# Down projection of a decoder layer: column halves of one strip on the two halves of the array, the residual multiplied into the same bank, the last norm's moments exchanged

## The chip, the cores and the metric

The kernel runs on the 8 cores of one Trainium2 chip. Each core computes 64 of the 512 tokens of one decoder layer; the cores don't talk to each other. The time is device microseconds of the slowest core. Before the change it is 340.31 us, the median of 3 runs (339.88 to 341.18).

## The reference, cut to what matters

The layer is a hybrid of attention heads, a cross-attention into 256 memory tokens, and a gated MLP with a causal convolution of width 3. Each of the three adds its input times alpha and is followed by a layer norm. The change lies in the third:

```python
def conv_glu_ffn(x, w_up, conv_w, conv_b, w_down):
    u = x @ w_up                                   # 1024 -> 2 * 2816
    u = lax.conv_general_dilated(u, conv_w, ...) + conv_b
    g, val = jnp.split(u, 2, axis=-1)
    return (jax.nn.gelu(g) * val) @ w_down         # 2816 -> 1024

x = layer_norm(ALPHA * x + conv_glu_ffn(x, ...), ln3_g[l], ln3_b[l])   # ALPHA = 2 ** 0.25
```

The norm is over the 1024 columns of each token: mean, variance, 1 / sqrt(variance + 1e-5), gain and bias. All values are 32-bit floats.

## The kernel before, in words

The weights come from HBM as a stream of units (`UNITS`), each 128 partitions by 1024 floats (512 KB), in the order in which they are used. SyncE issues all their loads (`load`), each into a slot of a ring; a load waits until the unit that had its slot before is used.

Most weights are split on chip into a high part (ScalarE rounds it, `round_strip`) and a low part (VectorE subtracts, `split_low`), and one product is three passes of TensorE over the parts. The "native" units are multiplied as they are, in full 32-bit floats: a quarter of the up units (`up_native`), and all 22 down units.

The MLP runs in 11 groups (`GROUPS`), each of 256 gate and 256 value columns. Group i on TensorE: four up units into `UP_BANKS`; after the second of them, `turn_up(i - 1)` turns the results of the group before with 4 transposes, so that ScalarE (`first_taps`, `gelus`) and VectorE (`convolve`, `gate`) can make two tiles of gated activations (`gated`, 128 features by 64 tokens each; it lies in `mem_q_flat`); and from i = 3 on (`DOWN_LAG`), `down_pair` multiplies the two down strips of group i - 3. The last three groups' down strips, 6 of the 22, come after the loop.

A down strip is 128 features by 1024 output columns, and the 64 tokens fill only half of the array's 128 columns. So `down_pair(i, h)` gives strip i to the array's left half (PSUM partitions 0 to 63) and strip i + 1 to the right half (partitions 64 to 127), for output columns 512h to 512h + 511, into bank 4 for h = 0 and bank 5 for h = 1. In the end each bank holds two partial sums, one above the other, of the same outputs, and they are added on VectorE.

The residual is the third norm's input. It lies with features on the partitions (`x1`, in `tab_rows`), so in group 0 TensorE turns it with 8 transposes (line 1123) into banks 2 and 3, and ScalarE copies it to `x2_tok` (line 1426), 64 partitions by 1024. `turn_up(0)` and `turn_up(1)`, which write to these banks, wait for the copies (`res_evac`).

At the end VectorE, per half h: alpha times residual plus the left sum (line 1860), plus the right sum (1862), statistics (`bn_stats`, 1863); then `bn_aggr` (1865), `find_rstd` on ScalarE (1277, 1278), subtract the mean and multiply by the gain (1868), multiply by 1 / sqrt and add the bias (1872, in two halves), and SyncE stores each half (594). All of these are on 64 partitions.

## Time and profile before

| | |
|---|---|
| median of 3 runs | 340.31 us (339.88 to 341.18) |
| profiled execution | 337.79 us |
| its span, slowest core (core 0) | 336.0 us |
| spans of the 8 cores | 329.7 to 336.0 us |
| TensorE busy | 312.0 us (93%) |
| VectorE busy | 204.7 us (61%) |
| ScalarE busy | 169.2 us (50%) |
| moved by DMA | 74.91 MB, mean 223 GB/s |

The profile is of one execution. Times in it count from the first instruction of the core shown, which is core 0 unless another is named. PE is TensorE's multiplying, PEld its weight loading, DVE is VectorE, ACT is ScalarE, POOL is GpSimd, SP is SyncE; an engine's name with a q is its instruction queue. The chain of waits follows the work that ended last backward from the end.

### The profile page before, as it was taken

To read this page: it belongs to the slowest core of one execution; us is meant where nothing else is said; L and a number is where in the kernel's file an instruction comes from. 1 tells how busy PE (TensorE), PEld (TensorE's weight loads), DVE (VectorE), ACT (ScalarE), POOL (GpSimd) and SP (SyncE) were. 2 spreads that over 40 slices of the span, in tenths; PEclk is the share of its full clock that TensorE was granted. 3 is DMA by queue.
4 is the path that set the end of the run, shared out by engine and by line. 5 is a ranking of instruction groups with operands and counts; after the bars stand their busy time and mean duration, and the time that the engine had idled before them with its cause. 6 is when DMAs were issued, how large, how long until landed. Compare 5 with 4: busy or idle time off the path is not lost.

```text
span 336.0 us, 4719 instructions; the slowest of 8 cores (329.7 to 336.0 us)
## 1 busy us (share of the span) xinstructions
PE 312.0 (93%) x1703; PEld 211.5 (63%) x1703; DVE 204.7 (61%) x420; ACT 169.2 (50%) x311; POOL 33.8 (10%) x23
## 2 busy tenths in 40 slices
PE   6799999979998999969899999899999999999980
PEld 5677778556776777636579999776555444444420
DVE  2841332866879457597723448778779666655246
ACT  3643222854465244583215557573698666653240
POOL 0049600890000000000000000000000000000000
PEclk9999999999999999996999999999999999999997
DMA  6999967484200032579999930999999999999001
GB/s 163 316 283 358 334 218 215 150 268 184 64 0 2 0 125 65 197 238 296 317 320 303 332 130 15 322 314 327 336 310 352 308 331 350 340 323 371 7 3 31
DMA packets 21094, 74.91 MB, mean 223 GB/s; under 512 B 2373, under 2 KB 2501, under 8 KB 20685
## 3 DMA queue, kind: packets, MB, share of 16 engines
q1 hardware_dynamic: 20618, 71.43, 64.9%
q10 hardware_dynamic: 453, 3.17, 3.2%
q8 instruction: 14, 0.23, 0.3%
q14 instruction: 9, 0.07, 0.1%
HBM read 74.32 MB, written 0.27 MB: 222 GB/s over the span
## 4 chain that ended last, share of the span: by engine, by line
PE 68%; DMA 11%; DVE 11%; issue 5%; ACT 3%; SPq 0%; DVEq 0%; ACTq 0%
PE ps L671 13%; PE ps L689 12%; DMA prob_rows<-stream 9%; PE ps L732 9%; PE ps L1079 7%; DVE w_lo L1461 4%; PE ps L938 4%; PE ps L1063 3%; PE ps L1105 3%; PE ps L998 3%; PE ps L949 2%; PE ps L770 2%; DMA x_raw<-x_window 2%; PE ps L982 2%; PE ps L810 1%
## 5 line engine op out<-in xcount | busy, mean ns | idle before, releaser
L1151 ACT ACTIVATE w_hi<-ring 128x1024 fp32r<-128x1024 f32 x42 | 43.5, 1056 | 34.6 <-PE ps L671 13.8
L1461 DVE TENSOR_TENSOR w_lo<-ring,w_hi 128x1024 fp32r<-128x1024 f32 x33 | 43.2, 1330 | 9.1 <-ACT w_hi L1151 8.6
L671 PE MATMUL ps<-x_hi,w_hi 128*128 128x512 f32 x64 | 26.9, 421 | 4.3 <-DVE x_lo L1479 2.8
L671 PE MATMUL ps<-x_lo,w_hi 128*128 128x512 f32 x64 | 26.0, 406 | 0.0
L671 PE MATMUL ps<-x_hi,w_lo 128*128 128x512 f32 x64 | 25.9, 405 | 0.0
L689 PE MATMUL ps<-w_hi,x_hi 128*128 128x512 f32 x64 | 25.9, 404 | 0.0
L689 PE MATMUL ps<-w_lo,x_hi 128*128 128x512 f32 x64 | 25.0, 390 | 0.0
L689 PE MATMUL ps<-w_hi,x_lo 128*128 128x512 f32 x64 | 25.0, 390 | 0.0
L610 POOL TENSOR_TENSOR w_lo<-ring,w_hi 128x1024 fp32r<-128x1024 f32 x9 | 22.5, 2516 | 18.7 <-ACT w_hi L1151 18.7
L1395 ACT ACTIVATE bias_rows<-ps,cols 128x64 f32<-128x64 f32 x44 | 15.0, 402 | 18.3 <-PE ps L1090 18.3
L1228 ACT ACTIVATE prob_rows<-prob_rows,neg_max 66x512 f32<-66x512 f32 x20 | 14.4, 720 | 19.3 <-DVE neg_max L1583 19.3
L1512 DVE TENSOR_TENSOR k_lo<-ps,k_hi 128x512 fp32r<-128x512 f32 x8 | 5.5, 691 | 26.1 <-ACT k_hi L1157 26.1
L671 PEld LDWEIGHTS ps<-x_hi,w_hi 128*128 128x128 f32 x64 | 12.7, 198 | 10.3 <-issue 3.9
L1583 DVE CUSTOM_DVE_ANT_0 prob_rows<-ps,bias_rows 66x512 f32<-66x512 f32 x20 | 13.4, 682 | 6.9 <-issue 6.6
L1105 PE MATMUL ps<-ring,mem_q_flat 128*64 128x512 f32 x56 | 17.2, 602 | 0.0
L1814 DVE SCALAR_TENSOR_TENSOR bias_rows<-ps,cols,bias_rows 128x64 f32<-128x64 f32 x44 | 10.3, 275 | 10.6 <-ACT bias_rows L1395 10.6
L1461 DVE TENSOR_TENSOR w_lo_more<-ring,w_hi_more 128x1024 fp32r<-128x1024 f32 x11 | 13.3, 1218 | 4.7 <-ACT w_hi_more L1151 4.7
L1079 PE MATMUL ps<-w_hi,in_hi 128*66 128x512 f32 x34 | 16.0, 470 | 0.0
L1461 DVE TENSOR_TENSOR w_lo_last<-ring,w_hi_last 128x1024 fp32r<-128x1024 f32 x12 | 14.5, 1219 | 1.6 <-ACT w_hi_last L1151 1.6
L1063 PE MATMUL ps<-ring,tab_rows 128*66 128x512 f32 x32 | 15.3, 602 | 0.0
L689 PEld LDWEIGHTS ps<-w_hi,x_hi 128*128 128x128 f32 x64 | 12.0, 188 | 4.9 <-issue 2.5
L671 PEld LDWEIGHTS ps<-x_hi,w_lo 128*128 128x128 f32 x64 | 12.6, 197 | 2.9
(243 smaller groups left out, 706.1 us busy)
## 6 DMA issues: line engine op xcount, KB each, us to landing
ring<-stream SPq DMA_DIRECT2D x95, 512.0 KB, 11.5
extra<-stream SPq DMA_DIRECT2D x19, 512.0 KB, 13.4
prob_rows<-stream SPq DMA_DIRECT2D x8, 512.0 KB, 14.4
forget_rows<-stream SPq DMA_DIRECT2D x6, 512.0 KB, 15.0
x_raw<-x_window SPq DMA_DIRECT2D x8, 256.0 KB, 7.4
ring<-stream SPq DMA_DIRECT2D x4, 256.0 KB, 7.2
mem_t<-mem_cols ACTq DMA_DIRECT2D x1, 1024.0 KB, 11.3
mem_tok<-mem_rows ACTq DMA_DIRECT2D x1, 1024.0 KB, 15.5
```

The source lines that it names most:

```text
L610: pool.tensor_tensor(part(False, n), slot(u), part(True, n).bitcast(F32), ALU.subtract).then_inc(part_lo_pool, 1)
L671: mm = pe.matmul(ps[:, bank, :], w[:, rows], x[:, k, :], start=(k == 0 and t == 0), stop=(k == KT - 1 and t == 2))
L689: mm = pe.matmul(ps[:, tok, :], x[:, 2 * q + k, ts], w[:, cs], start=(q == 0 and k == 0 and t == 0), stop=(q == 3 and k == 1 and t == 2))
L732: mm = pe.matmul(ps[0:width, banks[h], :], x[:, n, 0:width], w[:, cs], start=(n == 0 and t == 0 and fresh), stop=(n == KT - 1 and t == 2))
L938: mm = pe.matmul(ps[:, MEMQ_BANKS[j % 2], h * NQ:h * NQ + WIDE], slot(u)[:, c:c + P], act_flat[:, f * NQ:f * NQ + WIDE], start=(k == 0), s ...
L1063: mm = pe.matmul(ps[0:NQ, UP_BANKS[i % 2], :], x1[:, k, 0:NQ], slot(u)[:, cs], start=(k == 0), stop=(k == KT - 1))
L1079: mm = pe.matmul(ps[0:NQ, UP_BANKS[i % 2], :], x[:, k, 0:NQ], w[:, cs], start=(k == 0 and t == 0), stop=(k == KT - 1 and t == 2))
L1105: mm = pe.matmul(ps[OWN * j:OWN * (j + 1), DOWN_BANKS[h], :], gated[:, i + j, :], slot(u)[:, cs], start=(i == 0), stop=(i == FT - 2), skip ...
L1151: act.activation(part(True, n), slot(u), ACT.Copy).then_inc(part_hi, 1)
L1228: act.activation(row, row, ACT.Exp, bias=neg_max[:, m:m + 1], scale=-1.0, accum_out=den[:, m:m + 1]).then_inc(exp_done, 1)
L1395: ins = act.activation(conv[:, i % 2, j, :], ps[:, UP_T_BANKS[g][i % 2], j % 2 * NQ + HALO:(j % 2 + 1) * NQ], ACT.Identity, bias=col(COL_C ...
L1461: vec.tensor_tensor(part(False, n), slot(u), part(True, n).bitcast(F32), ALU.subtract)\
```

## The change

The two halves of the array now take the two column halves of one strip: `down(i)` multiplies strip i's columns 0 to 511 into partitions 0 to 63 of bank 4, and its columns 512 to 1023 into partitions 64 to 127 of the same bank, both with the same activations as weights. Each half of the bank ends as a full sum, and the whole output lies on 128 partitions by 512. Each strip has its own waits, and gives its slot back alone.

The residual is no longer turned and copied. `keep_residual` multiplies `x1` by alpha times the identity (made once by GpSimd) into bank 4, as the first sums of the accumulation.

The last norm runs on 128 partitions by 512. A token's two halves lie 64 partitions apart, so each has the moments of 512 columns; TensorE multiplies the moments by two 64-column slices of the identity, which swaps them, and VectorE combines the two (mean: half the sum; variance: half the sum plus a quarter of the squared difference of the means). The stores are two halves of 64 partitions, one issued by SyncE and one by ScalarE. The gain and bias load has the same bytes, laid out for 128 partitions.

```diff
-RES_BANKS = [2, 3]
-DOWN_BANKS = [4, 5]
+DOWN_BANK = 4
+SWAP_BANK = 5
...
+        y_halves = mem_t[:, 0:2, :].rearrange("p a b -> p (a b)")
+        gain_rows = mem_tok[:, 0, :].rearrange("p (a b) -> p a b", a=2)
...
         @block.sync
-            for h in range(2):
-                sp.wait_ge(last_out, h + 1)
-                sp.dma_start(out[:, 512 * h:512 * (h + 1)], y_tok[:, 512 * h:512 * (h + 1)]).then_inc(stored, 16)
+            sp.wait_ge(last_out, 1)
+            sp.dma_start(out[:, 0:512], y_halves[0:OWN, :]).then_inc(stored, 16)
             sp.wait_ge(stored, 32)
...
         @block.gpsimd
+            pool.wait_ge(ident_made, 1)
+            pool.tensor_scalar(scaled_ident[:, :], ident[:, :], ALPHA, 1.0, ALU.mult, ALU.mult).then_inc(scaled_made, 1)
...
             def turn_up(i):
-                if i < 2:
-                    pe.wait_ge(res_evac, i + 1)
...
-            def down_pair(i, h):
-                cs = slice(512 * h, 512 * (h + 1))
-                for j in range(2):
-                    u = UNIT_AT["down", i + j]
-                    if h == 0:
-                        pe.wait_ge(slot_loaded[SLOT[u]], 16 * LOADS[u])
-                        pe.wait_ge(gate_made, i // 2 + 1)
-                    mm = pe.matmul(ps[OWN * j:OWN * (j + 1), DOWN_BANKS[h], :], gated[:, i + j, :], slot(u)[:, cs],
-                                   start=(i == 0), stop=(i == FT - 2), skip_group_check=True)
+            def keep_residual():
+                pe.wait_ge(scaled_made, 1)
+                for k in range(KT // 2):
+                    for h in range(2):
+                        pe.matmul(ps[OWN * h:OWN * (h + 1), DOWN_BANK, k * P:(k + 1) * P], x1[:, KT // 2 * h + k, HALO:NQ],
+                                  scaled_ident[:, :], start=(k == 0), stop=False, skip_group_check=True)
+            def down(i):
+                u = UNIT_AT["down", i]
+                pe.wait_ge(slot_loaded[SLOT[u]], 16 * LOADS[u])
+                pe.wait_ge(gate_made, i // 2 + 1)
+                for h in range(2):
+                    mm = pe.matmul(ps[OWN * h:OWN * (h + 1), DOWN_BANK, :], gated[:, i, :],
+                                   slot(u)[:, 512 * h:512 * (h + 1)], start=False, stop=(i == FT - 1),
+                                   skip_group_check=True)
...
+            down(FT - 1).then_inc(down_summed, 1)
+            pe.wait_ge(ln_var[2], 1)
             for h in range(2):
-                down_pair(FT - 2, h).then_inc(down_summed, 1)
+                mm = pe.matmul(ps[OWN * h:OWN * (h + 1), SWAP_BANK, 0:2], ident[:, OWN * (1 - h):OWN * (2 - h)],
+                               half_moments, start=True, stop=True, skip_group_check=True)
+            mm.then_inc(moments_swapped, 1)
...
         @block.scalar
-                    act.wait_ge(res_turned, 1)
-                    for h in range(2):
-                        act.activation(x2_tok[:, 512 * h:512 * (h + 1)], ps[0:OWN, RES_BANKS[h], :], ACT.Copy)\
-                            .then_inc(res_evac, 1)
...
-            find_rstd(2, OWN)
+            act.wait_ge(ln_var[2], 2)
+            chain(act.activation(last_ln, last_var, ACT.Ln, bias=eps[:, :]))
+            act.activation(last_rstd, last_ln, ACT.Exp, scale=-0.5).then_inc(ln_rstd, 1)
+            act.wait_ge(last_out, 1)
+            act.dma_start(out[:, 512:], y_halves[OWN:, :]).then_inc(stored, 16)
...
         @block.vector
-            for h in range(2):
-                cs = slice(512 * h, 512 * (h + 1))
-                vec.wait_ge(down_summed, h + 1)
-                chain(vec.scalar_tensor_tensor(y_tok[:, cs], x2_tok[:, cs], ALPHA, ps[0:OWN, DOWN_BANKS[h], :], ALU.mult,
-                                               ALU.add))
-                chain(vec.tensor_tensor(y_tok[:, cs], y_tok[:, cs], ps[OWN:2 * OWN, DOWN_BANKS[h], :], ALU.add))
-                vec.bn_stats(stats[0:OWN, h, :], y_tok[:, cs]).then_inc(ln_stats[2], 1)
...
+            vec.wait_ge(down_summed, 1)
+            chain(vec.bn_stats(half_stats, ps[:, DOWN_BANK, :]))
+            vec.bn_aggr(half_moments, half_stats).then_inc(ln_var[2], 1)
+            vec.wait_ge(moments_swapped, 1)
+            other = ps[:, SWAP_BANK, 0:2]
+            chain(vec.tensor_tensor(apart, half_moments[:, 0:1], other[:, 0:1], ALU.subtract))
+            chain(vec.tensor_tensor(moment_sums, half_moments, other, ALU.add))
+            chain(vec.scalar_tensor_tensor(apart, apart, 0.25, apart, ALU.mult, ALU.mult))
+            vec.scalar_tensor_tensor(last_var, moment_sums[:, 1:2], 0.5, apart, ALU.mult, ALU.add).then_inc(ln_var[2], 1)
+            chain(vec.tensor_scalar(last_mean, moment_sums[:, 0:1], 0.5, None, ALU.mult))
             vec.wait_ge(last_gains_loaded, 16)
-            chain(vec.scalar_tensor_tensor(y_tok, y_tok, mean_var[0:OWN, 0:1], gain_rows[:, 0, :], ALU.subtract, ALU.mult))
+            chain(vec.scalar_tensor_tensor(y_halves, ps[:, DOWN_BANK, :], last_mean, gain_rows[:, 0, :], ALU.subtract,
+                                           ALU.mult))
             vec.wait_ge(ln_rstd, 2)
...
+            vec.scalar_tensor_tensor(y_halves, y_halves, last_rstd, gain_rows[:, 1, :], ALU.mult, ALU.add)\
+               .then_inc(last_out, 1)
```

TensorE's instructions at the end of the program, before: `ring` and `forget_rows` are slots of the weight stream, `mem_q_flat` the gated activations, `tab_rows` the up results that `turn_up` turns.

```order
L1105 MATMUL ps<-ring,mem_q_flat 64x512 [waits gate_made,slot_loaded5]
L1105 MATMUL ps<-forget_rows,mem_q_flat 64x512 [waits gate_made,slot_loaded19]
L1105 MATMUL ps<-ring,mem_q_flat 64x512
L1105 MATMUL ps<-forget_rows,mem_q_flat 64x512
L1105 MATMUL ps<-ring,mem_q_flat 64x512 [waits gate_made,slot_loaded7]
L1105 MATMUL ps<-ring,mem_q_flat 64x512 [waits gate_made,slot_loaded4]
L1105 MATMUL ps<-ring,mem_q_flat 64x512 x2
L291 UNCONDITIONAL_BRANCH
```

The same place now, where `last_small` holds the moments and `ident` the identity:

```order
L1113 MATMUL ps<-ring,mem_q_flat 64x512 [waits gate_made,slot_loaded5]
L1113 MATMUL ps<-ring,mem_q_flat 64x512
L1113 MATMUL ps<-forget_rows,mem_q_flat 64x512 [waits gate_made,slot_loaded19]
L1113 MATMUL ps<-forget_rows,mem_q_flat 64x512
L1113 MATMUL ps<-ring,mem_q_flat 64x512 [waits gate_made,slot_loaded7]
L1113 MATMUL ps<-ring,mem_q_flat 64x512
L1113 MATMUL ps<-ring,mem_q_flat 64x512 [waits gate_made,slot_loaded4]
L1113 MATMUL ps<-ring,mem_q_flat 64x512
L1143 MATMUL ps<-last_small,ident 64x2 [waits ln_var2]
L1143 MATMUL ps<-last_small,ident 64x2
L291 UNCONDITIONAL_BRANCH
```

As many matmuls of strips as before stand there, now one strip after the other, each pair with one wait ahead of it in place of two waits inside the first of two pairs; behind them come the two that exchange the moments. VectorE's last instructions, before (`den` holds the small columns, `mem_t` the residual and the output, `mem_tok` gain and bias):

```order
L1860 SCALAR_TENSOR_TENSOR mem_t<-mem_t,ps 64x512 [waits down_summed,res_evac]
L1862 TENSOR_TENSOR mem_t<-mem_t,ps 64x512 [waits vec_step]
L1863 BN_STATS den<-mem_t 64x6 [waits vec_step]
L1860 SCALAR_TENSOR_TENSOR mem_t<-mem_t,ps 64x512 [waits down_summed]
L1862 TENSOR_TENSOR mem_t<-mem_t,ps 64x512 [waits vec_step]
L1863 BN_STATS den<-mem_t 64x6 [waits vec_step]
L1865 BN_AGGR den<-den 64x2 [waits ln_stats2]
L1868 SCALAR_TENSOR_TENSOR mem_t<-mem_t,den,mem_tok 64x1024 [waits last_gains_loaded,ln_var2]
L1872 SCALAR_TENSOR_TENSOR mem_t<-mem_t,den,mem_tok 64x512 [waits ln_rstd,vec_step]
L1872 SCALAR_TENSOR_TENSOR mem_t<-mem_t,den,mem_tok 64x512
```

And now:

```order
L1867 BN_STATS last_small<-ps 128x6 [waits down_summed]
L1868 BN_AGGR last_small<-last_small 128x2 [waits vec_step]
L1872 TENSOR_TENSOR last_small<-last_small,ps 128x1 [waits moments_swapped]
L1873 TENSOR_TENSOR last_small<-last_small,ps 128x2 [waits vec_step]
L1874 SCALAR_TENSOR_TENSOR last_small<-last_small 128x1 [waits vec_step]
L1875 SCALAR_TENSOR_TENSOR last_small<-last_small 128x1 [waits vec_step]
L1876 TENSOR_SCALAR last_small<-last_small 128x1
L1878 SCALAR_TENSOR_TENSOR mem_t<-ps,last_small,mem_tok 128x512 [waits last_gains_loaded,vec_step]
L1881 SCALAR_TENSOR_TENSOR mem_t<-mem_t,last_small,mem_tok 128x512 [waits ln_rstd,vec_step]
```

Nine wide instructions and one narrow one became three wide ones and six narrow ones.

## Rows read from the trace of the kernel before

**Rows 1.** Busy time of PE, PEld, DVE, ACT, POOL; then TensorE's granted clock, DMA.
```profile
240.00:326.00 86.00, 85.67 (x369) 39.87 (x369) 52.69 (x128) 53.34 (x98) 0.00 (x0) 1.00 0.83 277
326.00:336.00 10.00, 0.74 (x4) 0.00 (x0) 6.99 (x10) 0.50 (x2) 0.00 (x0) 0.77 0.12 26
```

**Rows 2.** Timeline of ScalarE: the residual's copies; TensorE's one wait in the groups.
```profile
244.69 1.06 ACT L1426 ACTIVATE mem_t<-ps 64x512 f32<-64x512 f32 x2
...
299.65 0.47 PE L1090 MATMUL ps<-ident,tab_rows 66*128 66x66 f32 x4 [0.33 <-ACT tab_rows L1386]
```

**Rows 3.** Timeline of VectorE and ScalarE at the end: start, duration, engine, line.
```profile
326.00 0.68 DVE L1860 SCALAR_TENSOR_TENSOR mem_t<-mem_t,ps 64x512 f32<-64x512 f32 x1 [1.43 <-PE ps L1105]
326.71 0.69 DVE L1862 TENSOR_TENSOR mem_t<-mem_t,ps 64x512 f32<-64x512 f32 x1
327.44 0.69 DVE L1863 BATCH_NORM_STATS2 den<-mem_t 64x6 f32<-64x512 f32 x1
...
330.31 0.20 DVE L1865 BATCH_NORM_AGGREGATE den<-den 64x2 f32<-64x12 f32 x1
330.55 0.29 ACT L1277 ACTIVATE den<-den,eps 64x1 f32<-64x1 f32 x1 [5.50 <-DVE den L1865]
330.55 1.28 DVE L1868 SCALAR_TENSOR_TENSOR mem_t<-mem_t,den,mem_tok 64x1024 f32<-64x1024 f32 x1
330.88 0.20 ACT L1278 ACTIVATE den<-den 64x1 f32<-64x1 f32 x1
331.86 1.41 DVE L1872 SCALAR_TENSOR_TENSOR mem_t<-mem_t,den,mem_tok 64x512 f32<-64x512 f32 x2
```

**Rows 4.** The stores' line: durations of issue, starts, time to landing.
```profile
L594 SPq DMA_DIRECT2D out<-mem_t x2: 512/528/545, 332.6 to 333.3; - x2
...
DMA to landing us min/median/max: 2.3/2.3/2.3
```

**Rows 5.** Timeline of TensorE: one down step, and the last multiplications.
```profile
318.78 0.39 PE L1079 MATMUL ps<-w_hi,in_lo 128*66 128x512 f32 x1
319.10 0.64 PE L1105 MATMUL ps<-ring,mem_q_flat 128*64 128x512 f32 x1
319.10 0.64 PE L1105 MATMUL ps<-extra,mem_q_flat 128*64 128x512 f32 x1
319.58 0.59 PE L1105 MATMUL ps<-ring,mem_q_flat 128*64 128x512 f32 x1
...
325.27 1.04 PE L1105 MATMUL ps<-ring,mem_q_flat 128*64 128x512 f32 x4
325.70 1.04 PE L1105 MATMUL ps<-ring,mem_q_flat 128*64 128x512 f32 x4
```

**Rows 6.** Groups by form: VectorE on 128 partitions out of PSUM.
```profile
L1512 DVE TENSOR_TENSOR k_lo<-ps,k_hi 128x512 fp32r<-128x512 f32 x8 | 5.5, 691 | 26.1 <-ACT k_hi L1157 26.1
```

**Rows 7.** Timeline: from a small matmul to VectorE, and from VectorE to TensorE.
```profile
169.14 0.28 PE L886 MATMUL ps<-rstd_diag,lift 66*68 66x66 f32 x2
...
169.46 0.22 DVE L1685 TENSOR_TENSOR mix<-ps,cols 68x66 f32<-68x66 f32 x1 [2.64 <-PE ps L886]
...
234.21 1.52 DVE L1796 TENSOR_SCALAR bias_rows<-ps,den 66x512 f32<-66x512 f32 x2 [0.60 <-ACT den L1278]
...
235.79 0.46 PE L867 MATMUL ps<-ident,bias_rows 66*128 66x66 f32 x4 [0.25 <-DVE bias_rows L1796]
```

**Rows 8.** Timeline: two narrow VectorE instructions, one after the other.
```profile
21.17 0.16 DVE L1505 TENSOR_TENSOR lam_s<-lam_s 128x1 f32<-128x1 f32 x1 [0.27 <-ACT lam_s L1191]
21.36 0.15 DVE L1506 TENSOR_SCALAR lam_s<-lam_s 128x1 f32<-128x1 f32 x1
```

**Rows 9.** Timeline of TensorE: the warm-up of 9 matmuls, the residual's transposes.
```profile
232.48 2.17 PE L697 MATMUL ps<-ident 128*128 128x128 f32 x18
...
242.23 1.04 PE L1123 MATMUL ps<-ident,tab_rows 128*64 128x128 f32 x8
243.10 1.45 PE L1063 MATMUL ps<-ring,tab_rows 128*66 128x512 f32 x3
```

More of the change, by code:

```diff
@@ L390, in build_layer @@
         x1_rows = bias_rows[0:NX, D:2 * D]
-        x2_tok = mem_t[0:OWN, 0:4, :].rearrange("p a b -> p (a b)")
-        y_tok = mem_t[0:OWN, 4:8, :].rearrange("p a b -> p (a b)")
-        gain_rows = mem_tok[0:OWN, :, :]
+        y_halves = mem_t[:, 0:2, :].rearrange("p a b -> p (a b)")
+        gain_rows = mem_tok[:, 0, :].rearrange("p (a b) -> p a b", a=2)
+        half_stats, half_moments, moment_sums = last_small[:, 0:6], last_small[:, 6:8], last_small[:, 8:10]
+        apart, last_mean, last_var = last_small[:, 10:11], last_small[:, 11:12], last_small[:, 12:13]
+        last_ln, last_rstd = last_small[:, 13:14], last_small[:, 14:15]
         small = den[:, 0:16]
@@ L501, in build_layer @@
         gate_made = sem("gate_made")
-        res_turned = sem("res_turned")
-        res_evac = sem("res_evac")
+        scaled_made = sem("scaled_made")
+        moments_swapped = sem("moments_swapped")
         down_summed = sem("down_summed")
@@ L1120, in _ @@
                 if i == 0:
-                    for k in range(KT):
-                        mm = pe.transpose(ps[0:OWN, RES_BANKS[k // 4], (k % 4) * P:(k % 4 + 1) * P],
-                                          x1[:, k, HALO:NQ], ident[:, :])
-                    mm.then_inc(res_turned, 1)
+                    keep_residual()
                 if i >= DOWN_LAG:
-                    down_pair(2 * (i - DOWN_LAG), 0)
-                    down_pair(2 * (i - DOWN_LAG), 1).then_inc(direct_used, 2)
+                    for j in range(2):
+                        down(2 * (i - DOWN_LAG) + j).then_inc(direct_used, 1)
             turn_up(GROUPS - 1)
-            for i in range(2 * (GROUPS - DOWN_LAG), FT - 2, 2):
-                down_pair(i, 0)
-                down_pair(i, 1).then_inc(direct_used, 2)
+            for i in range(2 * (GROUPS - DOWN_LAG), FT - 1):
+                down(i).then_inc(direct_used, 1)
+            down(FT - 1).then_inc(down_summed, 1)
+            pe.wait_ge(ln_var[2], 1)
             for h in range(2):
-                down_pair(FT - 2, h).then_inc(down_summed, 1)
+                mm = pe.matmul(ps[OWN * h:OWN * (h + 1), SWAP_BANK, 0:2], ident[:, OWN * (1 - h):OWN * (2 - h)],
+                               half_moments, start=True, stop=True, skip_group_check=True)
+            mm.then_inc(moments_swapped, 1)
         @block.scalar
@@ L1854, in _ @@
             gate(GROUPS - 1)
-            vec.wait_ge(res_evac, 2)
-            for h in range(2):
-                cs = slice(512 * h, 512 * (h + 1))
-                vec.wait_ge(down_summed, h + 1)
-                chain(vec.scalar_tensor_tensor(y_tok[:, cs], x2_tok[:, cs], ALPHA, ps[0:OWN, DOWN_BANKS[h], :], ALU.mult,
-                                               ALU.add))
-                chain(vec.tensor_tensor(y_tok[:, cs], y_tok[:, cs], ps[OWN:2 * OWN, DOWN_BANKS[h], :], ALU.add))
-                vec.bn_stats(stats[0:OWN, h, :], y_tok[:, cs]).then_inc(ln_stats[2], 1)
-            vec.wait_ge(ln_stats[2], 2)
-            vec.bn_aggr(mean_var[0:OWN, :], stats[0:OWN, :, :].rearrange("p a b -> p (a b)")).then_inc(ln_var[2], 1)
-            vec.wait_ge(ln_var[2], 1)
+            vec.wait_ge(down_summed, 1)
[8 more added lines that the diff above has]
+            chain(vec.tensor_scalar(last_mean, moment_sums[:, 0:1], 0.5, None, ALU.mult))
             vec.wait_ge(last_gains_loaded, 16)
-            chain(vec.scalar_tensor_tensor(y_tok, y_tok, mean_var[0:OWN, 0:1], gain_rows[:, 0, :], ALU.subtract, ALU.mult))
+            chain(vec.scalar_tensor_tensor(y_halves, ps[:, DOWN_BANK, :], last_mean, gain_rows[:, 0, :], ALU.subtract,
+                                           ALU.mult))
             vec.wait_ge(ln_rstd, 2)
-            for h in range(2):
-                cs = slice(512 * h, 512 * (h + 1))
-                vec.scalar_tensor_tensor(y_tok[:, cs], y_tok[:, cs], rstd_col[0:OWN, 0:1], gain_rows[:, 1, cs], ALU.mult,
-                                         ALU.add).then_inc(last_out, 1)
+            vec.scalar_tensor_tensor(y_halves, y_halves, last_rstd, gain_rows[:, 1, :], ALU.mult, ALU.add)\
+               .then_inc(last_out, 1)
 def build_program(nc):
@@ L1980 @@
         "stream": lay_out_stream(a),
-        "last_norm": np.ascontiguousarray(np.broadcast_to(np.stack([a["ln3_g"][0], a["ln3_b"][0]])[None], (OWN, 2, D))),
+        "last_norm": np.repeat(np.stack([a["ln3_g"][0], a["ln3_b"][0]]).reshape(2, 2, D // 2).transpose(1, 0, 2), OWN, axis=0),
         "mem_rows": np.ascontiguousarray(mem.reshape(MT, P, D).transpose(1, 0, 2)),
```

4 lines of the change are left out of this document (3 added, 1 removed).

## The prediction

> **What bounds the kernel now.** I read three views: the busy table by stretches, for the engine that sets the pace; the timeline of the last 10 us, because most of the edit is there; and TensorE's timeline through one down step and the residual, for what the array pays per instruction.
>
> In the MLP the bound is TensorE: from 240 to 326 us it is busy 85.67 of 86.00 us at the full granted clock, VectorE 52.69, ScalarE 53.34 [rows 1]. The one wait that the trace shows for it in the groups is 0.33 us, on ScalarE's copy of an up result [rows 2]. So what the edit adds to TensorE there is added to the time, and what it takes from ScalarE there is worth next to nothing. From 326 to 336 us TensorE is through (0.74 us busy) and VectorE is busy 6.99 us [rows 1]: the tail is one chain, in which each step waits for the last. VectorE starts at 326.00 and ends at 331.86 + 1.41 = 333.27 [rows 3]; then come the store and the end of the program, 336.0 - 333.27 = 2.73 us, of which 2.3 are issue to landing [rows 4].
>
> **A reading that the sum needs first.** A native 32-bit matmul leaves two records. Line 886 is one matmul in the code and stands as x2 [rows 7], the 9 warm-ups as x18 [rows 9]; a transpose leaves one (8 in the code, x8 [rows 9]). So a pair of down matmuls on the two array halves is two steps of 0.43 us (325.70 - 325.27 [rows 5]), 0.86 us in all. Both halves of a pair start at the same time, 319.10 [rows 5]: they do run side by side.
>
> **Down strips in the loop.** 44 down matmuls before and after, 512 columns each, in 22 pairs side by side, both times into one bank per pair. Only the partner changes: the same strip's other columns, in place of the next strip. 22 pairs by 0.86 us both times: 0. The waits move: two inside the first of two pairs become one ahead of each pair. After a group's first step the next comes at 319.58 - 319.10 = 0.48, not 0.43 [rows 5]; if a wait between pairs costs these 0.05, that is 11 x 0.05 = 0.5 us, if not nothing. I take 0, since all the weights and gates have long arrived. Each strip gives its slot back one pair earlier. SyncE, which has nothing else queued, can then issue a load 0.86 us sooner; as TensorE doesn't wait for loads this is 0.
>
> **Residual.** Removed: 8 transposes, 243.10 - 242.23 = 0.87 us [rows 9]. Added: 8 native matmuls of 128 columns, 16 records, in 8 steps if the halves go side by side. A warm-up record of the same 128 columns takes 2.17 / 18 = 0.12 us [rows 9], a transpose 0.87 / 8 = 0.11. So 8 x 0.11 to 8 x 0.12 = 0.9 us. The array also has to go over to halves and back. Between the last full-width matmul and a group's first pair there are 319.10 - 318.78 = 0.32 us [rows 5], and a single-pass record of 512 columns needs about half of the 0.43 of a step, so about 0.1 each way. Sum 1.1 against 0.87: 0.25 us slower, on the bound. Bounds: not side by side, 16 x 0.12 + 0.2 = 2.1, 1.25 slower; no switch and 0.11 a step, 0.
>
> The Trainium skill (TensorEngine Tiling, "Key Properties") says that changing the tiling mode, and not only the tile, drains TensorE. The trace agrees with its 0.1 us ahead of a pair [rows 5]. By this rule the residual pays two changes that the transposes didn't; without it the edit would cost 0.05 rather than 0.25.
>
> ScalarE loses two copies, 1.06 us [rows 2], and `turn_up(0)` and `turn_up(1)` a wait that isn't seen. ScalarE has over 30 us of idle time in this stretch [rows 1]: 0. Next late there is what was late before, TensorE. What ScalarE gains can at most remove the 0.33 us of [rows 2] on this core. GpSimd makes the scaled identity long ahead: it isn't busy at all from 240 on [rows 1], nothing is queued behind it, and TensorE reads it at about 242. VectorE loses nothing in the loop.
>
> **The tail, step by step, on the clock of this execution.**
> Before, VectorE could start on bank 4 at 326.00, because the last h = 0 pair was done one pair ahead of the last h = 1 pair. Its last record starts at 325.27 and ends 0.59 later, at 325.86; VectorE starts 0.14 after that. Now both halves end with the last pair: 325.70 + 1.04 = 326.74, plus 0.12 (0.03 to 0.14): sums ready at 326.86. That is 0.86 us lost at the start.
> - `bn_stats` from PSUM, 128 x 512. VectorE's time goes by elements per partition, not by partitions: 128 x 512 out of PSUM is 0.691 [rows 6], 64 x 512 0.68 to 0.69 [rows 3]. With the 0.03 to the next start, 0.72: 327.58.
> - `bn_aggr` 0.20 [rows 3]: 327.78.
> - Exchange. VectorE to TensorE: 234.21 + 1.52 = 235.73 to 235.79, 0.06. A small native matmul of two records to its reader: 169.46 - 169.14 = 0.32 [rows 7]. Here there are two, side by side, on an idle array that has to load its weights first: I take 0.06 + 0.44 = 0.50: 328.28. Lower 0.38, upper 0.06 + 2 x 0.32 = 0.70, as the clock granted over the last 10 us is 0.77 and so falls toward the 1.2 GHz level once TensorE idles [rows 1].
> - Four narrow instructions to the variance, one after the other: 21.36 - 21.17 = 0.19 each [rows 8], 0.76: 329.04. Bounds 0.17 and 0.25 each, since two read PSUM (0.22 for line 1685 with 66 elements [rows 7]).
> - The mean 0.19, then subtract and gain from PSUM 0.72: 329.95. Beside it ScalarE's logarithm and exponential, 0.04 + 0.29 + 0.04 + 0.20 [rows 3]: ready at 329.61, hidden. Before, they were hidden under the 1.28 us of line 1868; the cover is thinner now (0.34 us), and enough.
> - Last multiply and add 0.70: 330.65.
>
> Before 333.27, now 330.65: 2.62 us. Three wide steps of 0.7 us stand where there were nine, one of them double; the later start, the exchange and five narrow steps take 2.3 us of that back. The store: before, the first half went out under the last instruction, and only the second counted, issue to landing 2.3. Now both go at once, from two queues, with the same 2.3 each, and twice the bytes at the end: I take 0.1 more, bounds 0 and 0.5 (one issue takes 0.53 [rows 4], if the two don't go side by side).
>
> The Trainium skill (DMA: Bandwidth & Descriptors, "Issuing engines are not separate DMA queues") says that transfers issued by several engines run on the same 16 DMA engines, and that issuing from two saves only the sequencer's time. By it the second queue is worth one issue and no landing; this agrees with leaving the 2.3 us whole.
>
> **Sum**, against the profiled execution: 337.79 (span 336.0 and 1.79 around it) - 2.62 + 0.1 + 0.25 = 335.5, 2.3 us less. The median of the runs shown is 340.31, 2.5 above the profiled execution. The tail and the residual are the same work in every run, so I take off the same 2.3: 338.0 us, 0.68% less. About 0.5% (1.7 us, 338.6) is what a measurement of this kernel can tell from no change.
>
> With all bounds at the good end: 0.25 (residual) + 0.1 (store) + 0.12 (exchange) + 0.1 (narrow) + 0.1 (reader) = 0.7 more gain, 337.3. At the bad end: 1.0 + 0.4 + 0.2 + 0.3 = 1.9 less, 339.9, and the 0.5 of the waits on top, 340.4.
>
> **Rivals.**
> 1. *The small steps cost more.* The residual's short matmuls don't run side by side (1.25 instead of 0.25), or the exchange runs at the lower clock and the stores behind each other (0.2 + 0.4). For: the trace shows no pair as short as 128 columns, and no store with another beside it. Against: the long pairs start together. Either alone makes it 338.6 to 339.0, both 339.6: no change. Typical 339.1.
> 2. *More is gained.* The slowest cores do lose time to loads: ScalarE's copy came 0.33 us late behind them [rows 2], and the removed copies and earlier slots give part back, while the residual's 0.25 fits under such a wait. 338.0 - 0.33 - 0.25 = 337.4, with the good ends of the tail 337.0.
> 3. *The halves of a strip don't go side by side*, since both matmuls now stream from the same slot and load the same activations, and all pairs go to one bank, where before two banks took turns. Each step then takes two: 44 x 0.43 = 18.9 us, 338.0 + 18.9 = 356.9. This decides from 2.3 / 44 = 0.05 us more per step on. For: the trace never shows two halves reading one slot. Against: pairs write one bank side by side [rows 5], and line 1079 adds to one bank at full pace over and over.
> 4. *The edit doesn't do what it says*: the tail is no longer the end because the other core's or another engine's work is. Nothing in the last 10 us is such work (TensorE 0.74, ScalarE 0.50 us [rows 1]); under 0.01.
>
> **How the numbers follow.** Forecast 338.0, own range 337.3 to 338.7: 0.60. Rival 1, 339.1: 0.21. Rival 2, 337.2: 0.14. Rival 3 (whole, 356.9, or some part of it): 0.05. The range 336.7 to 339.7 holds the first, the second and most of the rest. Faster by over 0.5%: the forecast but for 0.06 near its edge, and rival 2: 0.68. Slower: rival 3 and a little of rival 1's bad end: 0.06. Within 0.5%: 0.26.
>
> **What would show it.** The residual line with 16 records in 1.1 us, pairs starting together; down steps still 0.43 apart, groups as long as before; `bn_stats` starting about 0.12 us after the last matmul's end; the exchange at 0.5 us from `bn_aggr`'s end to the first subtraction; ScalarE ready before the gain step ends; VectorE's tail 3.8 us, where it was 7.3; 2.8 us from its end to the span's. It is wrong if down steps are longer than 0.43, if the residual takes over 1.5 us, if VectorE waits for ScalarE, or if the stores land later than 2.8 us after issue.

## The result, and the profile after

The changed kernel took 336.07 us (median of 6 runs, 334.23 to 337.29 but for one of 376.10) where the kernel before took 340.10 (6 runs beside it): a ratio of 0.9895, interval 0.9851 to 0.9939, so 2.1 to 5.1 us less. The forecast was 338.0 (336.7 to 339.7). The direction was right; the time lies 0.6 us under the range. The same kernel was timed three times more against the kernel before: 0.9932 (0.9902 to 0.9962), 0.9898 (0.9856 to 0.9940) and 0.9897 (0.9859 to 0.9935). The four together, each weighed by its interval, give 0.991, give or take 0.002: 3.0 us less, where 2.3 were forecast.

The medians in this document count every run, also one like that of 376.10 us, in which half of the chip ran at a lower granted clock (0.82 to 0.89 against 0.99); ratios and spans leave such runs out, and of the chip that ran `again_after_3`, `folded_2`, `moved_tiles` and `pairs_wait` they use only the four cores of the half that was not slowed.

The tail is where most of the gain is. The changed kernel's timeline of VectorE, ScalarE, TensorE and the stores at the end of its slowest core, core 3 (span 333.1 us; the times are not those of core 0 of the kernel before, only distances compare):

```profile
324.28 1.89 PE L1113 MATMUL ps<-ring,mem_q_flat 128*64 128x512 f32 x8
326.21 0.70 DVE L1867 BATCH_NORM_STATS2 last_small<-ps 128x6 f32<-128x512 f32 x1 [2.49 <-PE ps L1113]
326.94 0.18 DVE L1868 BATCH_NORM_AGGREGATE last_small<-last_small 128x2 f32<-128x6 f32 x1
327.18 0.28 PE L1143 MATMUL ps<-last_small,ident 128*64 128x2 f32 x4 [1.02 <-DVE last_small L1868]
327.51 0.16 DVE L1872 TENSOR_TENSOR last_small<-last_small,ps 128x1 f32<-128x1 f32 x1 [0.39 <-PE ps L1143]
327.70 0.16 DVE L1873 TENSOR_TENSOR last_small<-last_small,ps 128x2 f32<-128x2 f32 x1
327.89 0.16 DVE L1874 SCALAR_TENSOR_TENSOR last_small<-last_small 128x1 f32<-128x1 f32 x1
328.09 0.16 DVE L1875 SCALAR_TENSOR_TENSOR last_small<-last_small 128x1 f32<-128x1 f32 x1
328.16 0.15 DVE L1876 TENSOR_SCALAR last_small<-last_small 128x1 f32<-128x1 f32 x1
328.28 0.29 ACT L1444 ACTIVATE last_small<-last_small,eps 128x1 f32<-128x1 f32 x1 [4.08 <-DVE last_small L1875]
328.34 0.75 DVE L1878 SCALAR_TENSOR_TENSOR mem_t<-ps,last_small,mem_tok 128x512 f32<-128x512 f32 x1
328.61 0.20 ACT L1445 ACTIVATE last_small<-last_small 128x1 f32<-128x1 f32 x1
329.13 0.75 DVE L1881 SCALAR_TENSOR_TENSOR mem_t<-mem_t,last_small,mem_tok 128x512 f32<-128x512 f32 x1
329.91 0.55 SPq L597 DMA_DIRECT2D out<-mem_t  x1
329.91 0.58 ACTq L1447 DMA_DIRECT2D out<-mem_t  x1
```

VectorE is through 329.88 - 326.21 = 3.67 us after its start, where it was 7.27 [rows 3]. The exchange takes 327.51 - 327.12 = 0.39 us from one VectorE instruction's end to the next one's start. ScalarE is ready at 328.81, before the gain step ends at 329.09. From the last step of down matmuls (its record starts at 326.17 - 0.59 = 325.58) to the end of the span there are 7.5 us, where there were 9.8: 336.0 - 326.15, and 326.15 is 325.70 + 1.04 - 0.59, the start of the last record [rows 5]. Over all cores of four profiled kernels with the old tail and seven with the new one, this distance is 9.82 us (9.76 to 9.87) and 7.49 us (7.43 to 7.68): the tail's gain is 2.3 us, and to within 0.3 us it is the same on every core.

The stores, from the same kernel's DMA view (last column: us from issue to landing):

```profile
out<-mem_t SPq DMA_DIRECT2D x1, 128.0 KB, 2.5
out<-mem_t ACTq DMA_DIRECT2D x1, 128.0 KB, 2.8
```

Before, each of the two landed in 2.3 [rows 4]; of two side by side the later takes 2.8.

TensorE around the residual and in a down step, the same kernel and core:

```profile
240.21 0.39 PE L1084 MATMUL ps<-w_hi,in_lo 128*66 128x512 f32 x1
240.53 1.09 PE L1104 MATMUL ps<-scaled_ident,tab_rows 128*64 128x128 f32 x16
241.55 1.93 PE L1068 MATMUL ps<-ring,tab_rows 128*66 128x512 f32 x4
...
318.21 0.39 PE L1084 MATMUL ps<-w_hi,in_lo 128*66 128x512 f32 x1
318.53 1.08 PE L1113 MATMUL ps<-ring,mem_q_flat 128*64 128x512 f32 x4
319.44 1.03 PE L1113 MATMUL ps<-extra,mem_q_flat 128*64 128x512 f32 x4
```

The residual has the 16 records that were forecast, the two halves side by side: the next instruction starts 1.34 us after the last full-width one, of which 0.23 are that one's own, so 1.11 us against 0.87 before [rows 9]. A strip's four records start together in twos and take 0.91 us behind a change of mode and 0.86 otherwise. The halves of one strip go side by side as the two strips did [rows 5].

In the MLP TensorE is still the engine with almost no idle time, here 1.08 us; the two stretches of the changed kernel's core 3, in the columns of [rows 1]:

```profile
240.00:326.00 86.00, 84.92 (x371) 38.63 (x369) 51.58 (x126) 50.35 (x94) 0.00 (x0) 1.00 0.83 272
326.00:333.00 7.00, 0.45 (x6) 0.20 (x4) 3.08 (x9) 0.50 (x2) 0.00 (x0) 0.69 0.15 37
```

And its one wait in the groups is the one of [rows 2], longer on this core, from the changed kernel's view of waits (engine, line, waited for: us in total, times, longest):

```profile
PE ps L1093 <- ACT tab_rows L1396: 1.1, 1, 1.1
```

Around it, from the timeline of the same core:

```profile
297.47 1.06 ACT L1161 ACTIVATE w_hi_last<-prob_rows 128x1024 fp32r<-128x1024 f32 x1 [4.53 <-DMA prob_rows<-stream]
298.43 0.67 ACT L1396 ACTIVATE tab_rows<-ps,cols 66x512 f32<-66x512 f32 x1
299.15 0.46 PE L1093 MATMUL ps<-ident,tab_rows 66*128 66x66 f32 x4 [1.06 <-ACT tab_rows L1396]
```

This wait is the thread that the experiments follow. TensorE has no up results to turn, because ScalarE's copy (line 1396) stands in its queue behind a rounding (line 1161), for which ScalarE had waited 4.53 us until the weights landed. How long TensorE's wait is differs from core to core and from run to run.

### The profile page after: what moved, and what is told of

Read it like the earlier page. It is cut to its first block, busy times and chain, and to the rows that moved or that the text cites. A ratio compares the mean times of both kernels' runs of the same rounds, so it can differ in the third digit from the quotient of the medians.

```text
span 333.1 us, 4738 instructions; the slowest of 8 cores (329.3 to 333.1 us)
## 1 busy us (share of the span) xinstructions
PE 310.9 (93%) x1715; PEld 210.1 (63%) x1715; DVE 198.5 (60%) x419; ACT 168.0 (50%) x309; POOL 31.7 (10%) x24
## 4 chain that ended last, share of the span: by engine, by line
PE 66%; DMA 15%; DVE 7%; issue 4%; SPq 3%; ACT 3%; POOL 1%; DVEq 0%; ACTq 0%
PE ps L694 12%; PE ps L737 12%; DMA prob_rows<-stream 10%; PE ps L676 8%; PE ps L1084 7%; DMA tab_rows<-tables 5%; PE ps L943 4%; PE ps L1068 3%; PE ps L1113 3%; PE ps L1003 3%; PE ps L954 2%; DVE w_lo L1471 2%; PE ps L775 2%; PE ps L987 2%; PE ps L790 1%
## 5 line engine op out<-in xcount | busy, mean ns | idle before, releaser
L1471 DVE TENSOR_TENSOR w_lo<-ring,w_hi 128x1024 fp32r<-128x1024 f32 x33 | 40.9, 1262 | 9.8 <-ACT w_hi L1161 9.2
L613 POOL TENSOR_TENSOR w_lo<-ring,w_hi 128x1024 fp32r<-128x1024 f32 x9 | 21.4, 2397 | 25.0 <-ACT w_hi L1161 25.0
L1824 DVE SCALAR_TENSOR_TENSOR bias_rows<-ps,cols,bias_rows 128x64 f32<-128x64 f32 x44 | 10.3, 275 | 9.9 <-ACT bias_rows L1405 9.9
L676 PEld LDWEIGHTS ps<-x_lo,w_hi 128*128 128x128 f32 x64 | 12.6, 197 | 2.5
```

Of the source, the lines that this page charges most:

```text
L613: pool.tensor_tensor(part(False, n), slot(u), part(True, n).bitcast(F32), ALU.subtract).then_inc(part_lo_pool, 1)
L676: mm = pe.matmul(ps[:, bank, :], w[:, rows], x[:, k, :], start=(k == 0 and t == 0), stop=(k == KT - 1 and t == 2))
L1471: vec.tensor_tensor(part(False, n), slot(u), part(True, n).bitcast(F32), ALU.subtract)\
```

## The experiments

Two theories stood after the first timing. **Tail only:** the traced parts are all there is, 2.3 us from the tail, less what the residual costs. **Loads too:** something in the change also shortens the waits for loads, and the slowest core, which sets the time, gains more than its tail.

### Is it more than the traced parts?

The changed kernel again, unchanged.

> The changed kernel once more, unchanged. It measured 4.0 us less than before in the medians, with an interval of 2.1 to 5.1 us on the ratio; the parts seen in the two traces give 2.2 us (tail 2.37 less from the last down step's start to the end, MLP 0.2 more). Theory 1, tail only: the effect is 2.2 us and the rest is which runs had cores held up by loads: ratio 0.993 to 0.994. Theory 2, fewer or shorter waits for loads as well: 3.5 to 4 us, ratio 0.988 to 0.990.

Measured 334.29 against 337.14 us: 0.9932 (0.9902 to 0.9962). Beside it the kernel before against itself.

> The kernel before against itself, to see how far two medians of the same kernel stand apart. Both theories: ratio 1.000. If it is off by 0.3% or more, the 1.7 us that were forecast too little can't be told from chance; if within 0.1%, they can.

Measured 337.04 against 337.14 us, 1.0007 (0.9980 to 1.0033). The two medians lie within the 0.1% that was named, but the interval is 0.3% either way: one timing of the changed kernel can't tell 2.3 from 3.5 us. Three further timings of the changed kernel, of which two gave ratios:

> The changed kernel a third time. Theory 1 (the effect is what the two traces show in parts, 2.35 us in the tail less 0.2 to 0.3 in the residual, 2.1): ratio 0.9937, between 0.992 and 0.995. Theory 2 (a further 1.5 us in the waits for loads, as the first timing of 4.0 us says): 0.989. With the two timings that stand, 0.9895 and 0.9932, a third near 0.993 settles on theory 1.

Measured 334.12 against 337.67: 0.9898 (0.9856 to 0.9940). Not the 0.993 that would have settled on tail only.

> The changed kernel a fifth time, on a chip where both dies run alike. If the effect on the time is the traced parts alone, ratio 0.993 to 0.994; if the slowest cores gain 0.6 us more, as on the undisturbed die of the last chip (mean over its cores 2.15 us less, its slowest core 3.5 us less), 0.990 to 0.992.

Measured 333.67 against 337.89: 0.9897 (0.9859 to 0.9935).

Each run lists the spans of its 8 cores, and these say more than its time. The table has the means over 112 runs with the old tail (the kernel before, `again_before`, `no_copies`, `wide_gains`) and 55 with the new one (`again_after`, `again_after_2`, `again_after_4`, `copies_back`, `narrow_gains`, `twos`, `one_queue`). The variants among them are told below, and none stood apart from its kind. The first timing is left out, as the spans of the kernel before were not listed beside it; its five runs have a mean of 333.8 us for the slowest core, more than the 55 of the later timings.

| span, mean over the runs | old | new | less |
|---|---|---|---|
| fastest core of a run | 330.15 | 328.47 | 1.7 us |
| mean of the 8 cores | 332.31 | 330.06 | 2.2 us |
| slowest core of a run | 335.19 | 332.25 | 2.9 us |

The uncertainty of the last row's difference is 0.2 us. So the average core gains what the traced parts give, the fastest less, and the slowest, which is the time, more.

Where the slowest core is slow can be read from the traces. In the profiled executions of these four old and eight new kernels (the first trace of the changed kernel is one), the slowest core of an execution is 3.2 and 2.5 us above the mean of its 8 cores. Of that, 2.5 and 1.85 us have arisen before the first up matmul of the MLP, 0.7 and 0.7 in the MLP, and nothing in the tail. The core that the prediction was worked out on, the slowest of its trace, reached the MLP 3.7 us behind the mean and lost only 0.1 us more in it. So most of what makes a core the slowest lies ahead of the MLP, in a part that the change leaves nearly as it was, and by these few executions the smaller distance of the new kernels arises there too.

### ScalarE's two copies

Put back into the changed kernel, and taken from the kernel before:

```diff
+                    act.wait_ge(res_turned, 1)
+                    for h in range(2):
+                        act.activation(mem_t[0:OWN, 4 + 2 * h:6 + 2 * h, :]..., ps[OWN * h:OWN * (h + 1), DOWN_BANK, :],
+                                       ACT.Copy).then_inc(res_evac, 1)
...
+                if i < 2:
+                    pe.wait_ge(res_evac, i + 1)
```

> The changed kernel with ScalarE's two residual-sized copies (64 x 512 out of PSUM, about 1.06 us) put back in group 0, and turn_up(0) and turn_up(1) waiting for them; the copied values are not used. Theory 1: ScalarE has the time, same as the changed kernel within 0.1%. Theory 2 (ScalarE's lost copies let the weights be rounded, and so slots come free and loads start, earlier): 1 to 1.8 us slower than the changed kernel.

> The kernel before without ScalarE's two copies of the residual and without the waits on them; the residual is so left out of the third norm's input. Theory 1: same as before, ratio 1.000. Theory 2: 1 to 1.8 us faster, ratio about 0.996.

The copies are there (`copies_back`, ScalarE's groups by form):

```profile
L1441 ACT ACTIVATE mem_t<-ps 64x512 f32<-64x512 f32 x2 | 1.2, 588 | 0.0
```

Measured: `copies_back` 333.70 against 337.14, 0.9909 (0.9867 to 0.9950), if anything quicker than the changed kernel beside it; `no_copies` 337.12 against 337.14, 1.0000 (0.9973 to 1.0027). ScalarE's 1.2 us are worth nothing that these intervals of 0.3 to 0.4% can show, and the theory that its time was the further gain (1 to 1.8 us) falls.

### The gain load, and the release of slots

Two other parts of the change touch the loads: the gain and bias come onto 128 partitions, and strips give their slots back one by one.

```diff
-            act.dma_start(gain_rows, last_norm).then_inc(last_gains_loaded, 16)
+            act.dma_start(mem_tok[:, 0, :].rearrange("p (a b) -> p a b", a=2), last_norm).then_inc(last_gains_loaded, 16)
```

> The kernel before with one part of the change alone: the last norm's gain and bias (512 KB) are loaded onto 128 partitions instead of 64. The tail still reads them as before, so it reads wrong gains; its instructions are the same. Over all runs the change took 1.6 us from a run's fastest core, but 2.5 to 3.3 us from its slowest, and this load landed after 8.5 instead of 9.8 us. Theory A (the load on 64 partitions holds up the weight loads at the start of the MLP): 0.7 to 1 us faster than before on the slowest core, distance from the fastest to the slowest core down from 5 toward 4 us, ratio 0.997. Theory B (the strips' slots come free one pair earlier) and theory C (chance): ratio 1.000.

> The changed kernel with the gain and bias load laid on 64 partitions as before (the norm then reads wrong gains, by the same instructions). Theory A: 0.7 to 1 us slower than the changed kernel, ratio to before 0.9937, distance from fastest to slowest core back to 5 us. Theories B and C: as the changed kernel, 0.991, distance 4 us.

```diff
-                    for j in range(2):
-                        down(2 * (i - DOWN_LAG) + j).then_inc(direct_used, 1)
+                    down(2 * (i - DOWN_LAG))
+                    down(2 * (i - DOWN_LAG) + 1).then_inc(direct_used, 2)
```

> The changed kernel with the down strips' slots in the loop given back two at a time, after the second strip, as before. Theory B: 0.7 to 1 us slower than the changed kernel, ratio 0.9937, distance from fastest to slowest core 5 us. Theories A and C: as the changed kernel, 0.991.

Here are the loads in the DMA views of `narrow_gains` (64 partitions) and then `wide_gains` (128):

```profile
mem_tok<-last_norm ACTq DMA_DIRECT2D x1, 512.0 KB, 10.3
```

```profile
mem_tok<-last_norm ACTq DMA_DIRECT2D x1, 512.0 KB, 8.3
```

The load's own time follows its width: over the slowest cores of 12 traces it lands after 9.2 to 10.3 us on 64 partitions and 8.1 to 9.2 us on 128. The time doesn't follow it: `wide_gains` 0.9998 (0.9963 to 1.0033), `narrow_gains` 0.9917 (0.9884 to 0.9950), `twos` 0.9895 (0.9863 to 0.9927). The slowest core's mean is 335.1 with the wide load and the old tail, and 332.5 and 331.9 in the other two. Both theories fall: each had asked for 0.7 to 1 us on the slowest core.

### The order of waits, and the place of the tiles

`pairs_wait` is `twos`, and the first strip of each two also waits for the second one's load; `moved_tiles` is the kernel before with the change's new tiles and GpSimd's one instruction.

> The changed kernel in which the first strip of each two waits for both strips' loads, and both slots are given back together: every wait of the pairs before is back, only the halves' partners differ. If the further 0.6 us on the slowest core comes from the second strip being needed and given back 0.86 us apart from the first, the slowest core's mean goes from 332.3 to 332.9 or more and the fastest stays at 328.5; if not, 332.3 as the others.

> The kernel before with nothing of the change but its two new tiles (scaled identity and last_small, so every later tile stands 576 bytes per partition further on) and GpSimd's one instruction. If the place of the tiles accounts for 0.6 us, the slowest core's mean goes from 335.2 to 334.6, ratio 0.998; if not, 1.000.

> The changed kernel a fourth time, beside folded on the same chip. All changed kernels with the same tail pooled stand at 332.3 for the slowest core, 2.9 us (0.2 us of uncertainty) under the kernels before, where the parts in the traces give 1.9 to 2.3. Chance: toward 0.993; a real further part: 0.990 to 0.992.

These gave no ratios, only the spans of four cores in each run. Their mean is 334.3 us for the kernel before, 334.8 for `moved_tiles` (10 of its 11 runs), 332.2 for the changed kernel and 332.2 for `pairs_wait`; the slowest of the four is 336.7, 336.8, 333.2 and 333.4, each give or take 0.2 to 0.5. Again the average gains 2.1 us and the slowest more, 3.3 to 3.5; neither edit moves that by as much as 0.6 us, as far as these uncertainties go.

### Who pays for TensorE's work

The changed kernel without `keep_residual`, and so without the residual in the last norm.

> The changed kernel without keep_residual, so that the residual is left out of the third norm's input. If TensorE bounds the MLP, the 16 records and the changes of mode, 1.1 us, come off the MLP on undisturbed cores: 83.6 counted from the first up unit's place falls by 1.1; if loads bound it, nothing. Ratio to before 0.990.

Measured 334.83 against 337.67, 0.9879 (0.9819 to 0.9940), by 3 runs: too few to tell it from the changed kernel. The traces tell more. From the first up matmul to the last down step the 8 cores of its profiled execution took 88.3 to 89.6 us, with a mean of 88.8. In the profiled executions of the changed kernel and its variants, 64 cores, that stretch is never under 89.55, 45 of them lie at 89.6 or 89.7, and the mean is 89.96. So the shortest stretch fell by 1.3 us (1.1 of line 1104, the rest not told apart), and the mean by 1.15: the average core gets most of the residual's work back.

The same view of the four kernels with the old parts, 32 cores: shortest 89.26, mean 89.84 us; the changed ones: shortest 89.55, mean 89.96. The new work raised the shortest stretches by 0.3 to 0.4 and the mean by 0.13, give or take 0.1. If one lifts each of the 32 old values to at least 89.65 and changes nothing else, their mean becomes 89.98. That would fit a stretch that is as long as the later of two, TensorE's own work and the landing of the loads, and then a core that waits for loads pays nothing for 0.25 us more on TensorE. But it is not shown. No kernel was run that changes the loads alone; and if the 19 of 64 cores above 89.7 gained nothing from less work on TensorE, the mean of `no_residual` could have fallen by 0.9 at most, where it fell by 1.15 (by its 8 cores, 0.2 either way). The slowest cores of the four old executions took 89.85, 89.67, 90.80 and 91.80 us, all of them at or above 89.65, so they are ones that could pay nothing.

### The stores, and a better kernel

Both stores from SyncE:

> The changed kernel with both stores issued by SyncE, one after the other. The second is issued 0.55 us later, so the tail from the last down step to the end grows from 7.47 to 7.8 or 8.0 us if landing is counted from issue; if both land by what the 16 DMA engines can write, it stays at 7.5.

```profile
330.99 0.75 DVE L1880 SCALAR_TENSOR_TENSOR mem_t<-mem_t,last_small,mem_tok 128x512 f32<-128x512 f32 x1
331.77 0.55 SPq L597 DMA_DIRECT2D out<-mem_t  x1
332.36 0.59 SPq L598 DMA_DIRECT2D out<-mem_t  x1
```

The second store is issued 0.59 us later, but then lands in 2.4 instead of 2.8, and the tail is 7.7 on all 8 cores instead of 7.5, less than the 7.8 to 8.0 that were expected: the second queue is worth 0.2 us. In the time, 0.9919 (0.9881 to 0.9957), that can't be seen.

The residual moved to where the array is in halves anyway:

```diff
-                if i == 0:
+                if i == DOWN_LAG:
                     keep_residual()
```

> The changed kernel with keep_residual moved from group 0 to right ahead of the first down strips in group 3, where the array is in halves anyway. If the 0.1 us ahead of and behind a stretch of half-array matmuls is a change of mode, two of them go: the 16 records cost 0.9 instead of 1.1 us, the MLP on undisturbed cores falls by 0.2 us from 83.6. If the 0.1 belongs to the short matmuls themselves, nothing changes.

TensorE's timeline in group 3 of core 0:

```profile
256.09 0.40 PE L1084 MATMUL ps<-w_hi,in_lo 128*66 128x512 f32 x1
256.42 1.09 PE L1104 MATMUL ps<-scaled_ident,tab_rows 128*64 128x128 f32 x16
257.34 1.03 PE L1113 MATMUL ps<-forget_rows,mem_q_flat 128*64 128x512 f32 x4
```

The 16 records now cost 257.34 - 256.42 = 0.92 us, where they cost 1.11: the 0.2 of two changes of mode are gone, as the row says. The shortest MLP stretch went from 89.55 to 89.06 and the mean of the 8 cores to 89.6, more than these 0.2; the other 0.3 are not explained. The time, 335.37 against 337.67, 0.9911 (0.9879 to 0.9943), doesn't show it.

`folded` has that, and a shorter exchange: one full-width matmul gives every partition the mean of both halves' moments.

```diff
-            vec.bn_aggr(half_moments, half_stats).then_inc(ln_var[2], 1)
+            chain(vec.bn_aggr(half_moments, half_stats))
+            vec.scalar_tensor_tensor(half_moments[:, 1:2], half_moments[:, 0:1], half_moments[:, 0:1], half_moments[:, 1:2],
+                                     ALU.mult, ALU.add).then_inc(ln_var[2], 1)
...
+            pe.matmul(ps[:, SWAP_BANK, 0:2], both[:, :], half_moments, start=True, stop=True).then_inc(moments_swapped, 1)
...
+            chain(vec.tensor_copy(moment_sums, ps[:, SWAP_BANK, 0:2]))
+            last_mean = moment_sums[:, 0:1]
+            vec.scalar_tensor_tensor(last_var, last_mean, last_mean, moment_sums[:, 1:2], ALU.mult, ALU.subtract)
```

> residual_late, and the exchange done by one full-width matmul with a constant matrix that gives the mean of both partitions' moments (0.5 at p = m and at |p - m| = 64), with the second moment about zero in place of the variance: one narrow step ahead of the matmul and two behind it, where five stood behind. Expected: three narrow steps of 0.19 us less one of them that is overlapped, 0.3 to 0.4 us off the tail of 7.47; ratio to before 0.9925, against 0.9937 for the changed kernel.

> folded a second time. From the tail's rows: the last down step to the end 7.3 instead of 7.5, and the MLP 0.5 shorter as in residual_late (residual next to down strips). Together 0.7 us faster than the changed kernel: about 0.998 of it, ratio to before 0.989. The first timing gave 0.986.

> folded beside the changed kernel. By the rows 0.7 us faster than the changed kernel (tail 0.2, MLP 0.5): 0.998 of it; by its first timing 1.3 us.

Its tail, core 5:

```profile
323.91 0.70 DVE L1872 BATCH_NORM_STATS2 last_small<-ps 128x6 f32<-128x512 f32 x1 [2.49 <-PE ps L1120]
...
325.13 0.38 PE L1150 MATMUL ps<-last_small,both 128*128 128x2 f32 x2 [1.27 <-DVE last_small L1874]
325.55 0.16 DVE L1878 COPY last_small<-ps 128x2 f32<-128x2 f32 x1 [0.47 <-PE ps L1150]
...
326.67 0.75 DVE L1886 SCALAR_TENSOR_TENSOR mem_t<-mem_t,last_small,mem_tok 128x512 f32<-128x512 f32 x1
```

VectorE is through after 327.42 - 323.91 = 3.51 us, 0.16 sooner and not 0.3 to 0.4: the full-width matmul takes a little longer to its reader (0.42 from its start, where the two halves take 0.33), and two of the removed steps had overlapped or are replaced by the step ahead of it. Measured 333.49 against 337.67, 0.9860 (0.9822 to 0.9898), and later 333.52 against 337.89, 0.9880 (0.9838 to 0.9921), where the changed kernel beside it had 333.67. In `folded_2` the mean of the four cores was 332.3 and the slowest 334.3, where the changed kernel had 332.2 and 333.2. It beats the kernel before by 4 us; that it beats the changed kernel (by 0.7 us on the mean of the cores, 329.4 against 330.1) is seen in the spans of two of the three chips and not in every timing.

## Why the prediction was right and wrong

**The reading of records was right and carried the sum.** Two records per native matmul put the last pair 0.86 us behind the one before; `bn_stats` started 0.63 us after the last record's start, where 0.71 was forecast.

**The tail:** 2.52 us less was forecast with the stores, 2.3 measured. The exchange took 0.39 instead of 0.50, and the mean's step overlapped the variance's, since no wait stands between them (328.09 and 328.16): 0.12 more. Against these, the two last wide steps take 0.75 and not 0.69: they take a scalar of each partition (the mean, the root) beside two tensors, and the row used for them has none [rows 6]. Line 1872 of before, which takes one too, needs 0.74 us each by its own view, against 0.68 for line 1860 with its constant; that row was there to be read. The store was the largest mis-sized term here: 0.1 was added for two side by side, and VectorE's end to the span's end went from 2.73 to 3.22, 0.5, the bad end of its bound. `one_queue` shows that it is the pair of them landing: apart, they land in 2.3 and 2.4. The Trainium skill (DMA: Bandwidth & Descriptors, "Issuing engines are not separate DMA queues") has it that issuing from a second engine saves only the time of the issue. The trace agrees that it saves no more: of the 0.59 us of an issue, 0.2 are left, as the later of two stores side by side lands 0.4 to 0.5 us later.

**The residual:** 0.25 slower by its row was forecast, 0.24 measured, with the changes of mode as their row said; `residual_late` took them away. The Trainium skill (TensorEngine Tiling, "Key Properties") has it that a change of tiling mode drains TensorE; the trace agrees, with 0.1 us a change. For the waits between pairs 0 was taken and 0.5 was the bound; the shortest MLP stretch rose by 0.3 to 0.4, of which the row explains 0.24.

**The step that failed** is the one from the profiled core to the time: "The tail and the residual are the same work in every run, so I take off the same 2.3: 338.0 us". The average core did gain 2.2 us. But the time is that of the slowest core, and its span fell by 2.9. The prediction's sum had no term for what another core, or a wait, adds or takes away there. The nearest that it came is rival 2, more gained by fewer waits for loads, with 0.14 and one core's 0.33 us as its size; the trace of before also had cores whose MLP took 90.1 and 90.7 us, beside the 89.8 of the core that was read. What the slowest core gains beyond the average is not settled. It may escape the residual's 0.25 us, if it waits for loads longer than that, as argued above; this would take the 2.05 us of tail and residual to 2.3.

**The second failed step** is the range. It added bounds of parts of the kernel, and none for the timing itself: the three runs shown span 1.3 us, later timings of the same kernel have medians of 337.1 to 337.9, and the kernel against itself gave 1.0007 with an interval of 0.3% either way. An absolute time 2.3 us under a median of three needs a range of 1 us for that alone. The miss of 1.9 us (338.0 to 336.07) is, in part by luck: 0.2 us of a lower median of the kernel before, 0.7 us that the slowest core gains over 2.3 in the pooled ratio, and about 1 us by which this timing's medians (4.0 us apart) lie beyond the pooled 3.0. Each of the four ratios has the forecast one (0.9932) in its interval; the pooled one, 0.9892 to 0.9929, just leaves it out.

**What stays open.** The slowest core gains 2.9 us (0.2 of uncertainty); the tail explains 2.3, and less if the residual is paid. The other 0.6 is not ScalarE's copies, the gain load or the release of the slots. The waits for the slots and the place of the tiles didn't show it either, but the four cores that could be used for these two leave an uncertainty of 0.5. It could lie ahead of the MLP, where the traces have the greater part of what makes a core the slowest, or in the MLP's waits, or be chance; no run here decides. Rivals 1 and 3 did not come: short pairs and the halves of one strip run side by side.

## What to carry to other kernels

Where the time is the slowest of several cores, read each stretch on all of them, and ask in which one the slowest core falls behind: here it was mostly ahead of the stretch that was changed. Work behind the last wait, as in this tail, is saved by every core. Whether work on the engine without idle time is paid by a core that also waits for loads was not settled here. Count the records of one instruction in the trace against the code before multiplying. And widen a forecast of an absolute time by how far two timings of the same kernel stand apart.

## What the runs showed of the hardware that was not expected

- Two stores of 128 KB issued at the same time from two queues landed after 2.4 to 2.5 and 2.7 to 2.8 us; two issued one after the other by the kernel before, after 2.3 each; issued 0.59 us apart in `one_queue`, after 2.3 and 2.4.
- A gain load of the same 512 KB landed about 1 us sooner on 128 partitions than on 64 (8.1 to 9.2 against 9.2 to 10.3 us on the slowest cores of 12 traces), without any effect on the time.
- VectorE's three-input instruction on 512 elements took 0.74 to 0.75 us with a scalar of each partition, out of PSUM or not (lines 1878, 1881 and, before, 1872), and 0.68 with a constant, out of PSUM (line 1860 before).
- Two narrow VectorE steps with no wait between them started 0.07 us apart, with a wait 0.19 to 0.20.
